# Prompt attention: the first value products of each head moved from behind group 3 to behind group 4

## The edit

The product of query blocks 6 and 7 (`outputs(g, 0, ...)`) is issued in the fourth group's step, directly ahead of the product of blocks 1 and 0, and no longer in the third group's step. It waits for the same slot as before (slot 5 of the head). Nothing else is different.

```diff
                         outputs(g - 1, 3, slot_of(G - 1, 1))
                         spread(g - 1)
                     transpose_probs(G, 2)
-                elif G % 4 == 2:
-                    outputs(g, 0, slot_of(G - 1, 1))
                 elif G % 4 == 3:
+                    outputs(g, 0, slot_of(G - 2, 1))
                     outputs(g, 1, slot_of(G - 1, 1))
             outputs(H - 1, 2, slot_of(NGROUPS - 1, 1))
             outputs(H - 1, 3, slot_of(NGROUPS - 1, 1))
```

## The computation

```python
logits = (jnp.einsum('bqhd,bkhd->bhqk', qb, k).astype(jnp.float32) * scale
          + (fq[..., None] - f_cum[:, :, None, :]))
logits = jnp.where(qpos[:, None] >= key_pos[None, :], logits, -jnp.inf)
probs = jax.nn.softmax(logits, axis=-1).astype(v.dtype)
return jnp.einsum('bhqk,bkhd->bqhd', probs, v)
```

## Where the time went without the edit

| | |
|---|---|
| time, median of 3 runs | 3030.84 us |
| span of the profiled execution | 3029.2 us |
| PE busy | 2972.5 us (98%) |
| DVE busy | 1894.4 us (63%) |
| ACT busy | 1012.2 us (33%) |
| transposes of prompt probabilities (L3451), first and last start | 1614.9 to 1848.5 us |
| first transposes (PE) of one head and of the next | 1702.55 and 1717.50 us |
| in 1703 to 1718 us: PE, PEld, DVE, ACT busy | 15.00, 13.44, 10.33, 8.93 us |
| granted clock in that window, share of full speed | 1.00 |

### One profiled run, no edit

One profiled execution on the slowest core, in us unless ns is written; L12 is line 12 of the kernel. 1 busy time (PEld: TensorE's weight loads), 2 busy tenths in 40 slices (PEclk: granted clock), 3 DMA queues, 4 the chain that ended last, 5 costly groups with the idle time before them and its releaser, 6 DMA issues.

```text
span 3029.2 us, 52682 instructions
## 1 busy us (share of the span) xinstructions
PE 2972.5 (98%) x21120; PEld 2847.2 (94%) x21120; DVE 1894.4 (63%) x2703; ACT 1012.2 (33%) x1711; POOL 783.2 (26%) x662
## 2 busy tenths in 40 slices
PE   8999999999999999999999999999999999999999
PEld 8999999999999999999978887669999999999998
DVE  5444266877787777453336666652767787766762
ACT  4111353222221116332235564443532222211262
POOL 1000004666650001000014651210146666300111
PEclk9999999999999999999999999999999999999999
DMA  3111112222232221123267976952212222322212
GB/s 111 43 44 46 43 50 65 76 72 82 72 123 87 86 94 42 43 102 112 96 162 177 201 136 216 397 228 101 71 50 72 86 71 72 112 109 91 73 49 73
DMA packets 248166, 305.56 MB, mean 101 GB/s; under 512 B 20853, under 2 KB 185717, under 8 KB 247682
## 3 DMA queue, kind: packets, MB, share of 16 engines
q1 hardware_dynamic: 223922, 222.59, 23.1%
q0 software_dynamic: 24016, 79.77, 8.6%
HBM read 238.47 MB, written 47.07 MB: 94 GB/s over the span
## 4 chain that ended last, share of the span: by engine, by line
PE 81%; DVE 4%; ACT 2%; issue 2%; DMA 0%; POOL 0%; DVEq 0%; ACTq 0%
PE psum L2841 20%; PE psum L2843 20%; PE psum L2842 20%; PE psum L2867 2%; PE psum L3476 2%; PE psum L3451 2%; PE psum L2861 2%; PE psum L2862 2%; PE psum L3436 1%; PE psum L3542 1%; PE psum L3437 1%; PE psum L3601 1%; PE psum L3404 1%; PE psum L3406 1%; PE psum L3405 1%
## 5 line engine op out<-in xcount | busy, mean ns | idle before, releaser
L2841 PE MATMUL psum<-xs_hi,form_high 128*128 128x272 f32 x1152 | 333.6, 290 | 10.9 <-DVE xs_lo L2252 10.9
L2843 PE MATMUL psum<-xs_hi,form_low 128*128 128x272 f32 x1152 | 334.1, 290 | 0.0
L2842 PE MATMUL psum<-xs_lo,form_high 128*128 128x272 f32 x1152 | 333.6, 290 | 0.0
L1168 ACT ACTIVATE w_hi<-raw 128x1024 fp32r<-128x1024 f32 x118 | 125.0, 1059 | 619.8 <-DVEq L1896 299.9
L2843 PE MATMUL psum<-hid_hi,w_lo 128*128 128x384 f32 (+1 forms) x1008 | 330.3, 328 | 0.0
L2841 PE MATMUL psum<-hid_hi,w_hi 128*128 128x384 f32 (+1 forms) x1008 | 329.9, 327 | 0.0
L2842 PE MATMUL psum<-hid_lo,w_hi 128*128 128x384 f32 (+1 forms) x1008 | 329.4, 327 | 0.0
L2383 DVE TENSOR_TENSOR y<-y,psum 128x384 f32<-128x384 f32 (+1 forms) x480 | 247.0, 530 | 117.1 <-PE psum L2843 116.6
L2861 PE MATMUL psum<-xs_hi,w_hi 128*128 128x384 f32 (+1 forms) x912 | 294.1, 327 | 0.0
L2862 PE MATMUL psum<-xs_hi,w_lo 128*128 128x384 f32 (+1 forms) x912 | 292.9, 326 | 0.0
L2841 PE MATMUL psum<-xs_hi,w_hi 128*128 128x384 f32 (+1 forms) x864 | 285.6, 330 | 0.2
(11 more groups left out here) (394 smaller groups left out, 7150.0 us busy)
## 6 DMA issues: line engine op xcount, KB each, us to landing
v_page<-in_cache_v POOLq DMA_DIRECT2D x64, 512.0 KB, 6.2
kpage<-in_cache_k SPq DMA_DIRECT2D x60, 512.0 KB, 7.5
hid_scratch<-gbuf SPq DMA_DIRECT2D x88, 272.0 KB, 2.1
hid_raw<-hid_scratch SPq DMA_DIRECT2D x22, 1088.0 KB, 5.2
raw<-in_w_down SPq DMA_DIRECT2D x42, 512.0 KB, 6.2
pair<-in_w_gate SPq DMA_DIRECT2D x36, 512.0 KB, 4.6
pair<-in_w_up SPq DMA_DIRECT2D x36, 512.0 KB, 4.9
raw<-in_w_in SPq DMA_DIRECT2D x24, 512.0 KB, 3.8
```

Of the source, the lines that this page charges most:

```text
L1168: A(out[:, :], src[:, :], ACT.Copy).then_inc(hi_ready, 1)
L2841: M(out, wh, xh, start=first, stop=False)
L2842: M(out, wh, xl, start=False, stop=False)
L2843: return M(out, wl, xh, start=False, stop=last)
```

## Expected

TensorE was taken to bound the prompt attention. Some 13.3 us more for heads 1 to 14, 0.3 us less in head 0 and 1 us more in the last gave 3030.84 + 14.0 = 3044.9 us, range 3037 to 3049 us.

## Measured

New time over old: 1.0042, so close to no change.

The kernel takes 3043.91 us (median of 4 runs, 3041.99 to 3046.87), where the kernel before took 3030.73 us beside it (4 runs, 3030.47 to 3032.08). The ratio is 1.0042, with a 95% interval of 1.0030 to 1.0054: 13.2 us slower, or 0.4%. The forecast was 3044.9 us.

The account below looks back on a forecast made before the run.

Parts of the forecast that it names:

- an exposed wait: Behind the third group's transposes TensorE would idle from 1711.51 to about 1712.80; net about 0.95 us more per head.
- Why the exponentials are late: Fourth group's exponentials end at 1712.73 because VectorE scales the previous head until 1709.33, before the 640- and 384-column maxima.
- head 0: The first head, with no scaling in its first group, should gain 0.3 us.
- The switches: Changing between transposes or scores and 64-wide value products costs 0.17 us each; one block fewer saves 0.34 us per head.
- The sum: Over the whole attention, 14.0 us added to 3030.84 us, with nothing given back afterwards: 3044.9 us.
- the last head: There the products only move behind transposes; 1 us more was allowed.
- The way to the other side: Exponentials keep ahead of TensorE, no wait appears, 16 times 0.34 us saved: 3025.4 us; chance of faster 0.03.

## Looking back

### Why the prediction was right

The kernel became slower by 13.2 us, 3043.91 us against 3030.73 us, ratio 1.0042 (1.0030 to 1.0054). The forecast was 3044.9 us.

- **The cause: an exposed wait.** I had said that the moved products hid a wait, and that it would appear without them. It did. Ahead of the next scores TensorE must wait for the fourth group's exponentials, which end 1.21 us after the third group's transposes have loaded their last weights. The moved products (1.51 us) had covered that time. Without them TensorE idled for 1.14 or 1.27 us in each of heads 1 to 14, with ScalarE's exponentials named as what ended it; before, the profile has no such wait from 1650 to 1840 us. With 16 of the 28 weight loads of the moved products put back in the old place, the wait shrank to 0.07 us beyond the 0.17 us of a switch between kinds of weights, and the kernel took 3031.23 us beside 3029.99 for the kernel before (ratio 1.0004, 0.9995 to 1.0013). Were the loss to go with the number of products moved, it would have been 5.7 us, outside that interval. This experiment settles the cause.
- **Why the exponentials are late.** I put it down to VectorE, which scales the finished head (1.39 us) before it makes the maxima. In the changed kernel with the scaling moved behind them the wait fell from 1.14 or 1.27 to 0.48 us. So the scaling is 0.7 to 0.8 us of it, and 0.48 us are there without it. That was the part I had wrong: I expected head 0, which has nothing to scale, to gain 0.3 us. It waited 0.48 us too and lost 0.14 (0.48 less 0.34). Even with the scaling out of the way the change doesn't pay: that kernel took 3036.08 us beside 3029.99 (ratio 1.0021, 1.0012 to 1.0030). The same late scaling in the kernel before gained nothing (3033.01 us, ratio 1.0009, 0.9999 to 1.0018): it is worth something only where the wait is open.
- **The switches.** The 0.34 us per head for two changes between 128-wide and 64-wide weights were right: in the kernel before, the product of blocks 1 and 0 joined to the products of the next head's first group, at a place without a wait, brought a head from 14.95 to 14.60 us and the kernel to 3026.04 us (ratio 0.9985, 0.9975 to 0.9994). The Trainium skill, page "TensorEngine Tiling (Array Packing)", section "Key Properties", says that a change of the tiling mode drains TensorE, while another tile of the same mode doesn't; it gives no time. The traces agree: 0.17 us at each border of a stretch, none inside it, though the products alternate between the two halves of the output partitions.
- **The sum.** Predicted were 0.95 us for each of heads 1 to 14 (13.3), 0.3 less in head 0 and 1.0 more in the last. The trace has 15.83 us per head on average instead of 14.95, 12.4 us over 14 heads; 0.14 us more in head 0 by its wait; 1.05 us in the last: 13.6 us. The 0.88 in place of 0.95 is from the odd heads, where the wait is 1.14 and not 1.27 us: I had read the numbers of one even head for all. That is 0.9 us too much, and head 0 was 0.4 us too little. The two misses partly cancel, so that the forecast of 14.0 us is closer to 13.6 than its terms are. The 1.0 us for the last head was allowed and not worked out; that it measured 1.05 is luck.
- **The way to the other side** was that VectorE and ScalarE, which I called busy for two thirds of the stage or less (VectorE's share is 69%, ScalarE's 60%), would keep ahead. They don't: their chain starts from TensorE's own work at the head's start (the copy of the last transposes, the scaling, the two maxima, the exponentials), and in both kernels its parts start at the same distances. An engine busy for 10.33 of 15.00 us can still be late where it counts.

### What to carry to other kernels

Before moving work of a saturated engine, look at what becomes ready while that work runs. If the next instruction's input arrives only in the middle of it, the work is a filler, and its neighbours' idle time will show where it stood; here 1.51 us of products covered 1.2 us of another engine's delay. A merger of like work saves its switches (0.34 us a head here) only if the block that leaves wasn't covering a wait: the product of blocks 1 and 0 could leave its place and the product of blocks 6 and 7 could not. And a filler need only be as long as the hole: 0.85 us of loads in it and the rest elsewhere cost 0.7 us in the trace and nothing that the medians can tell.

### What the runs showed of the hardware

**A copy and the next instruction overlap on VectorE in one head and not in the next.** The kernel before, two heads in succession:

```profile
1707.21 0.69 DVE L2681 COPY probT<-psum 128x512 f32<-128x512 f32 x1 [2.56 <-PE psum L3451]
1707.94 1.39 DVE L2696 TENSOR_TENSOR qo<-psum,rinv_row 64x512 f32<-64x512 f32 x2
...
1722.16 0.69 DVE L2681 COPY probT<-psum 128x512 f32<-128x512 f32 x1 [2.55 <-PE psum L3451]
1722.77 1.38 DVE L2696 TENSOR_TENSOR qo<-psum,rinv_row 64x512 f32<-64x512 f32 x2
```

The scaling starts 0.73 us after the copy's start in the first and 0.61 us in the second, that is once behind the copy's end and once before it. The first scales head 5, which is written to partitions 64 to 127, the second head 6, whose output starts at partition 0 like the copy's. The inputs of the scaling's first instruction start at partition 0 in both. With the scaling behind the 384-column maximum instead of the copy it starts 0.57 and 0.47 us after the maximum in turn. In TensorE's wait 1.27 and 1.14 us alternate in the same heads, about the same 0.12 us. The Trainium skill, page "VectorE: DVE Perf Modes", section "Two Vector instructions with no wait between them", has a model by which an instruction whose output starts in another group of 32 partitions than the last output into the same memory is held until all earlier ones are done. The trace agrees with it, but no run changed the partitions alone, so for this kernel the cause is argued and not shown.

**The clock halves in some runs at the start of the attention and not in others.** In head 0 the scores of the third group follow 1.30 us of idle time, in the kernel before as in the kernel where only the product of blocks 1 and 0 was moved (3026.04 us). The windows of 1614 to 1624 us (window, its length, then busy us of PE, PEld, DVE, ACT, POOL with instructions, granted clock, DMA share, GB/s), the kernel before:

```profile
1614.00:1624.00 10.00, 9.12 (x81) 8.09 (x80) 7.01 (x10) 7.18 (x18) 4.16 (x8) 1.00 1.05 301
```

The kernel with the product of blocks 1 and 0 moved:

```profile
1614.00:1624.00 10.00, 9.12 (x38) 8.33 (x39) 3.59 (x7) 4.09 (x10) 1.29 (x3) 0.51 0.83 255
```

In the second the granted clock is 0.51 of full speed, that is the lower level of 1.2 GHz, and a weight load takes 0.33 instead of 0.19 us. From those scores to the first value products it took 12.47 us (1613.84 to 1626.31), against 8.30 us (1613.70 to 1622.00) at full clock. Both kernels have the same instructions up to there, so it isn't the edit; the profiled run of the kernel with 16 of the 28 loads put back had it too (0.52), that of the changed kernel with the scaling later in part (0.90), and the other three didn't (1.00). The 33 runs of the kernel before lay between 3028.48 and 3035.86 us. The five with a mean granted clock of 0.993 or 0.994 took 3032.39 us or more, the 23 with 0.996 or 0.997 took 3032.29 or less, so the clock goes with much of that spread; where in those runs it was low isn't known, as they have no profile. That is why the length of the attention is read here from head 1 on, behind this place. The waits of 1.27 us that the change adds didn't lower the clock: it is 1.00 from 1600 to 1850 us in the profile after.
